# Unit vectors by whole tiles, and constant products into an unread PSUM bank beside HGRN2

## What was changed

The unit vectors: instead of summing q's and k's squares into four rows per pair of tiles, taking the root in rows of four and spreading it by products, each of the four 128x544 tiles is squared, summed and spread at once by one product with a block matrix of ones (`blk64`), rooted as a whole tile by ScalarE, and multiplied by VectorE. Only beta is still spread from rows. LANES is rewritten: key pages go four steps to a main step, value pages three, and the unit vectors beside HGRN2's last part. New are calls of `warm`: f32 products of the identity with a 128x512 tile of constants, into banks 4 or 2, that nothing reads: 8, 2, 2 and 2 beside HGRN2's prompt levels 4 to 7 (counted from 0), and 2 in each of seven steps of its last part.

```diff
@@ -256,6 +256,11 @@
 
         def mm(out, lhsT, rhs, start, stop):
             return nc.tensor.matmul(out, lhsT, rhs, start=start, stop=stop, skip_group_check=True)
+
+
+        def warm(b, n):
+            for _ in range(n):
+                mm(bank(b), ident, lev[:, 0:4, :].rearrange("p a b -> p (a b)"), True, True)
 
         def tr(out, in_, k):
             return nc.tensor.transpose(out, in_, ident[0:k, 0:k])
@@ -380,9 +385,9 @@
         g_A = carve(PROJ, base + 2176, 2176)
         g_N = carve(PROJ, base + 2 * 2176, 2176)
         g_QK = carve(PROJ, base + 3 * 2176, 2176)
-        g_sq = carve(XN, 2 * DH, 2, T)
+        g_sqs = [carve(XN, 2 * DH + i * T, T) for i in range(3)]
         g_kb = carve(XN, 2 * DH, 2, T)
-        g_norm = XN[0:H, 1216:1216 + T], SC[0:H, 8528:8528 + T]
+
 
         m = Carver(XN, 4 * T)
         t_tok = m(512)
@@ -1442,7 +1447,7 @@
                 yield
             yield
             pe.wait_ge(S("satt_o"), 1)
-            pe.wait_ge(S("g_beta"), 6)
+            pe.wait_ge(S("g_beta"), UNITS + 2)
             pick = ident.rearrange("p (g e h t) -> p g e h t", e=2, h=H, t=TS)
             for e in range(2):
                 for c_ in range(2):
@@ -1651,80 +1656,67 @@
         def half(ap, j):
             return ap[:, j * HT:(j + 1) * HT]
 
-        def spread_norm(pe, n):
-
-            hp, kind = n % 2, n // 2
-            src = rows[:, 2, :] if kind == 2 else g_norm[kind]
-            for j in range(2):
-                last = mm(bank(5 + j)[:, 0:HT], pairsel[0:H, hp, :], half(src, j), True, True)
-            last.then_inc(S("rows_spread"), 1)
+
+
+        UNITS = 4
+        UNIT_STEPS = 9
+
+        def unit_of(n):
+            return (gq, gk)[n // 2][:, n % 2, :]
 
         def unit_tensor(pe):
-            yield
-            for x in range(2):
-                pe.wait_ge(S("satt_pt_out"), 5)
-                pe.wait_ge(S("g_sq"), x + 1)
-                if x:
-                    pe.wait_ge(S("g_root"), 1)
-                for hp in range(2):
+            for x in range(UNIT_STEPS):
+                n = x - 1
+                if 0 <= n < UNITS:
+                    if n == 0:
+                        pe.wait_ge(S("satt_pt_out"), 5)
+                    else:
+                        pe.wait_ge(S("g_root"), 2 * n - 1)
+                    pe.wait_ge(S("g_sq"), n + 1)
                     for j in range(2):
-                        last = mm(bank(5 + j)[0:H, 0:HT], headsel[:, hp, :], half(g_sq[:, hp, :], j), hp == 0, hp == 1)
-                last.then_inc(S("g_sum"), 1)
+                        last = mm(bank(5 + j)[:, 0:HT], blk64, half(g_sqs[n % 3], j), True, True)
+                    last.then_inc(S("g_sum"), 1)
+                elif x in (5, 7):
+                    if x == 5:
+                        pe.wait_ge(S("g_root"), 2 * UNITS - 1)
+                    else:
+                        pe.wait_ge(S("g_beta"), UNITS + 1)
+                    for j in range(2):
+                        last = mm(bank(5 + j)[:, 0:HT], pairsel[0:H, x // 7, :], half(rows[:, 2, :], j), True, True)
+                    last.then_inc(S("rows_spread"), 1)
                 yield
+
+        def unit_scalar(s):
+            for x in range(UNIT_STEPS):
+                n = x - 2
+                if 0 <= n < UNITS:
+                    s.wait_ge(S("g_sum"), n + 1)
+                    for j in range(2):
+                        last = A.activation(half(g_sqs[n % 3], j), two(5)[j], ACT.Ln, bias=eps)
+                    last.then_inc(S("g_root"), 1)
+                    s.wait_ge(S("g_root"), 2 * n + 1)
+                    A.activation(g_sqs[n % 3], g_sqs[n % 3], ACT.Exp, scale=-0.5).then_inc(S("g_root"), 1)
+                if x < UNITS:
+                    if x == 3:
+                        s.wait_ge(S("g_beta"), 1)
+                    A.activation(g_sqs[x % 3], unit_of(x), ACT.Square).then_inc(S("g_sq"), 1)
                 yield
-            pe.wait_ge(S("g_root"), 3)
-            for n in range(6):
-                if n:
-                    pe.wait_ge(S("g_beta"), n)
-                spread_norm(pe, n)
-                yield
-                yield
-
-        def unit_scalar(s):
-            def squares(x):
-                if x:
-                    s.wait_ge(S("g_sum"), x)
-                for hp in range(2):
-                    last = A.activation(g_sq[:, hp, :], (gq, gk)[x][:, hp, :], ACT.Square)
-                last.then_inc(S("g_sq"), 1)
-
-            squares(0)
-            yield
-            yield
-            for x in range(2):
-                s.wait_ge(S("g_sum"), x + 1)
-                for j in range(2):
-                    last = A.activation(half(g_norm[x], j), two(5)[j][0:H, :], ACT.Ln, bias=eps[0:H, :])
-                last.then_inc(S("g_root"), 1)
-                if x == 0:
-                    squares(1)
-                    yield
-                    yield
-            s.wait_ge(S("g_root"), 2)
-            for x in range(2):
-                last = A.activation(g_norm[x], g_norm[x], ACT.Exp, scale=-0.5)
-            last.then_inc(S("g_root"), 1)
-            yield
-            for _ in range(12):
-                yield
 
         def unit_vector(v):
-            for _ in range(5):
-                yield
-            for n in range(6):
-                yield
-                hp, kind = n % 2, n // 2
-                v.wait_ge(S("rows_spread"), 2 + n + 1)
-                for j in range(2):
-                    if kind == 0:
-                        last = V.scalar_tensor_tensor(half(gq[:, hp, :], j), half(gq[:, hp, :], j), SCALE, two(5)[j], ALU.mult, ALU.mult)
-                    elif kind == 1:
-                        last = tt(half(gk[:, hp, :], j), half(gk[:, hp, :], j), two(5)[j], ALU.mult)
-                    else:
-                        v.wait_ge(S("g_beta"), 4)
+            for x in range(UNIT_STEPS):
+                n = x - 2
+                if 0 <= n < UNITS:
+                    v.wait_ge(S("g_root"), 2 * n + 2)
+                    V.scalar_tensor_tensor(unit_of(n), unit_of(n), SCALE if n < 2 else 1.0, g_sqs[n % 3], ALU.mult, ALU.mult)\
+                        .then_inc(S("g_beta"), 1)
+                elif x in (6, 8):
+                    hp = x // 8
+                    v.wait_ge(S("rows_spread"), 2 + hp + 1)
+                    v.wait_ge(S("g_beta"), UNITS)
+                    for j in range(2):
                         tt(half(g_kb[:, hp, :], j), half(gk[:, hp, :], j), two(5)[j], ALU.mult)
                         last = tt(half(gv[:, hp, :], j), half(gv[:, hp, :], j), two(5)[j], ALU.mult)
-                last.then_inc(S("g_beta"), 1)
+                    last.then_inc(S("g_beta"), 1)
                 yield
 
 
@@ -2102,6 +2094,8 @@
                     last.then_inc(S("tail_w"), 1)
                 if i + 1 < NT:
                     turn(i + 1)
+                if run == 0 and i < 4:
+                    warm(2, 2)
                 yield
                 pe.wait_ge(S("tail_tok_out"), 5 * run + i + 1)
                 if gdn:
@@ -2130,6 +2124,8 @@
                         r = slice((h % 2) * 64, (h % 2) * 64 + 64)
                         last = mm(bank(tail_s_st[run][h // 2])[r, :], t_tok[0:w, h * 64:(h + 1) * 64], vm_of(run)[0:w, h * 512:(h + 1) * 512], True, True)
                     last.then_inc(S("tail_st"), 1)
+                if run == 0 and i < 3:
+                    warm(2, 2)
                 yield
 
         t_rt = sm(2, NS)
@@ -2355,6 +2351,8 @@
                         m_ += 1
                     if j:
                         n += 1
+                    if w == P and j >= 4:
+                        warm(4, 8 if j == 4 else 2)
                     yield
             yield from tail_tensor(pe, 0, h_att_of, h_k1[:, 0], h_q1[:, 0], proj[:, C_HI:C_HI + 2, :], None, None)
 
@@ -2460,7 +2458,7 @@
                 ex = hl(g_p1[:, i % 4, :], w)
                 A.activation(ex, ex, ACT.Exp).then_inc(S("g_exp"), 1)
                 if i < 4:
-                    s.wait_ge(S("rows_spread"), 8 + i + 1)
+                    s.wait_ge(S("rows_spread"), 4 + i + 1)
                     A.activation(half(g_logd[:, i // 2, :], i % 2), bank(3 + 4 * (i % 2))[:, 0:HT], ACT.Copy).then_inc(S("rows_spread_out"), 1)
             s.wait_ge(S("rows_spread_out"), 4)
             link(A.activation(g_kbg, g_logd, ACT.Exp), "s")
@@ -2879,8 +2877,8 @@
             yield from hgrn
 
 
-        LANES = "m".join(["pp"] + ["pppp", "ppp"] * 9 + ["ppp"] + ["ppn"] * 3 + ["pp"] + ["ppu"] * 7 + ["ppuu"] * 5
-                         + ["pp"] * 5 + ["p"])
+        LANES = "m".join(["pp"] + ["pppp"] * 14 + ["ppp"] * 3 + ["p", "p", "pn", "pn", "n", "pp", "pp", "pp"] + ["ppp"] * 5
+                         + ["pppu"] * 4 + ["ppu", "ppu"] + ["u"] * 3 + ["pp", "p"])
 
         def lanes(main, pages_, unit, norm):
             steps = {"m": main, "p": pages_, "u": unit, "n": norm}
```

## The program it belongs to

```python
def l2_norm(x, eps=1e-6):
    return x * lax.rsqrt(jnp.sum(x * x, axis=-1, keepdims=True) + eps)

def moba_sample(...):                      # keys and values of 8 sequences, paged through page_table
    ...
    gate = jnp.einsum('bqhd,bnhd->bhqn', q, kmean)
    _, idx = lax.top_k(gate, n_sel)
    ...
    p = jax.nn.softmax(sc.astype(jnp.float32), axis=-1)
    o = jnp.einsum('bhqnk,bhqnkd->bhqd', p_sel, vs) + jnp.einsum('bhqk,bkhd->bhqd', p_own, own_v)

def gla_chunked(q, k, v, log_f, s0):       # HGRN2
    def step(S, inp):
        qc, kc, vc, gc = inp
        bcum = jnp.cumsum(gc, axis=1)
        ...
        att = jnp.einsum('blhk,bshk,blshk->blsh', qc, kc, dec)
        o = (jnp.einsum('blsh,bshv->blhv', att, vc)
             + jnp.einsum('blhk,bhkv->blhv', qc * jnp.exp(bcum), S))
        S = (jnp.exp(b_last[:, 0])[..., None] * S
             + jnp.einsum('bshk,bshv->bhkv', kc * jnp.exp(b_last - bcum), vc))
        return S, o

def gdn_mixer(qkv, z, beta_raw, a_raw, conv0, s0, conv_w, a_log, dt_bias, norm_w):
    ...
    q = l2_norm(q.reshape(b, L, GDN_HEADS, GDN_DK)) * GDN_DK ** -0.5
    k = l2_norm(k.reshape(b, L, GDN_HEADS, GDN_DK))
    ...
    o, s1 = gated_delta_chunked(q, k, v, beta, log_g, s0)   # uses k*beta and v*beta
```

## Baseline

| | before |
|---|---|
| median of three runs | 1516.91 us (1513.17 to 1518.27) |
| profiled execution, its own time | 1517.02 us |
| its span | 1515.3 us |
| granted TensorE clock, mean | 0.907 |
| TensorE busy | 1358.2 us (90%) |
| VectorE busy | 658.7 us (43%) |
| ScalarE busy | 467.9 us (31%) |
| GpSimd busy | 442.6 us (29%) |

### One profiled run, no edit

How to read it: one execution, slowest core, us unless ns; L and a number is a source line. 1 busy time by engine, 2 the same in 40 slices (tenths; PEclk the granted TensorE clock), 3 DMA queues, 4 the chain that set the end, 5 groups by cost and what they waited for, 6 DMA issues and landing times.

```text
span 1515.3 us, 24848 instructions
## 1 busy us (share of the span) xinstructions
PE 1358.2 (90%) x10080; PEld 1184.4 (78%) x10080; DVE 658.7 (43%) x1104; ACT 467.9 (31%) x769; POOL 442.6 (29%) x370
## 2 busy tenths in 40 slices
PE   5997999889767976888989898989899999989999
PEld 4997987656554556787879784439899999989998
DVE  4569944254665236653242924310763333330003
ACT  3322244254233014123345423203532222222221
POOL 5424431323103402003525050003234433434330
PEclk8998999879757556998969999999999999999999
DMA  4222230346306630003333040451223223222321
GB/s 122 79 62 70 74 114 1 118 147 192 106 0 196 183 111 1 1 7 119 112 113 98 29 167 22 169 185 56 70 76 93 84 86 96 84 77 77 91 64 60
DMA packets 177556, 136.85 MB, mean 90 GB/s; under 512 B 15011, under 2 KB 165972, under 8 KB 177442
## 3 DMA queue, kind: packets, MB, share of 16 engines
q1 hardware_dynamic: 167906, 113.85, 24.8%
q0 software_dynamic: 7200, 20.23, 4.4%
q10 hardware_dynamic: 2336, 1.18, 0.3%
HBM read 127.27 MB, written 7.96 MB: 89 GB/s over the span
## 4 chain that ended last, share of the span: by engine, by line
PE 75%; DVE 15%; ACT 4%; issue 2%; DMA 2%; POOL 1%; SPq 1%; DVEq 0%; POOLq 0%; ACTq 0%
PE PS L258 69%; PE PS L261 6%; DVE PROJ L1746 2%; DVE SC L626 1%; DVE PROJ L626 1%; DVE XN L887 1%; DVE XT L626 1%; DVE XN L626 1%; POOL W_LO L242 1%; DMA W_scratch<-in_cache_moba_v 1%; DVE PROJ L1747 1%; DVE XN_parts L878 1%; DVE RSQ L885 0%; DVE OM L1595 0%; DMA PROJ<-in_x_sample 0%
## 5 line engine op out<-in xcount | busy, mean ns | idle before, releaser
L242 POOL TENSOR_TENSOR W_LO<-W,W_HI 128x1024 fp32r<-128x1024 f32 (+1 forms) x130 | 317.3, 2445 | 797.8 <-ACT W_HI L233 797.8
L258 PE MATMUL PS<-XN_parts,W_HI 128*128 128x272 f32 x1184 | 341.9, 289 | 0.0
L258 PE MATMUL PS<-OM_parts,W_HI 128*128 128x272 f32 x960 | 279.0, 291 | 0.0
L258 PE MATMUL PS<-SC_parts,W_HI 128*128 128x272 f32 (+2 forms) x832 | 246.7, 296 | 14.7 <-POOL W_LO L242 13.5
L258 PE MATMUL PS<-SC_parts,W_LO 128*128 128x272 f32 (+2 forms) x832 | 243.1, 292 | 0.0
L258 PEld LDWEIGHTS PS<-XN_parts,W_HI 128*128 128x128 f32 x1184 | 224.6, 190 | 0.0
L258 PE MATMUL PS<-OM_parts,W_LO 128*128 128x272 f32 x704 | 203.9, 290 | 0.0
L233 ACT ACTIVATE W_HI<-W 128x1024 fp32r<-128x1024 f32 (+1 forms) x130 | 134.1, 1041 | 207.5 <-PE PS L258 207.5
L258 PEld LDWEIGHTS PS<-OM_parts,W_HI 128*128 128x128 f32 x960 | 183.2, 191 | 0.1
L258 PEld LDWEIGHTS PS<-SC_parts,W_HI 128*128 128x128 f32 x832 | 159.3, 191 | 19.3 <-POOL W_LO L242 12.5
L258 PEld LDWEIGHTS PS<-SC_parts,W_LO 128*128 128x128 f32 x832 | 159.1, 191 | 0.0
(11 more groups left out here) (375 smaller groups left out, 2259.6 us busy)
## 6 DMA issues: line engine op xcount, KB each, us to landing
W<-in_w_gu SPq DMA_DIRECT2D x44, 512.0 KB, 3.7
W<-in_w_in SPq DMA_DIRECT2D x30, 512.0 KB, 3.6
W_scratch<-in_cache_moba_k SPq DMA_DIRECT2D x64, 128.0 KB, 2.7
W_scratch<-in_cache_moba_k POOLq DMA_DIRECT2D x64, 128.0 KB, 2.6
W_scratch<-in_cache_moba_v SPq DMA_DIRECT2D x64, 128.0 KB, 2.1
W_scratch<-in_cache_moba_v POOLq DMA_DIRECT2D x64, 128.0 KB, 2.8
W<-in_w_xkv SPq DMA_DIRECT2D x16, 512.0 KB, 3.5
W<-in_w_down SPq DMA_DIRECT2D x16, 512.0 KB, 3.6
```

The lines of the kernel that those rows point to most:

```text
L242: nc.gpsimd.tensor_tensor(hi_lo(n)[1], raw_chunk(n), hi_lo(n)[0].bitcast(F32), ALU.subtract).then_inc(S("weights_split"), 1)
L258: return nc.tensor.matmul(out, lhsT, rhs, start=start, stop=stop, skip_group_check=True)
```

## Forecast, written ahead of the run

It took TensorE's order of work, its low clock and the incoming cache pages to bound the stage's end; gains of 9 us (tail) and 6 us (GDN's first matrices) led to 1502 us, range 1485 to 1526.

## On the chip

The kernel now needs 2.0% more time.

The changed kernel takes 1543.9 us (1542.08 to 1551.46, four runs) against 1515.04 us for the kernel before (1512.83 to 1518.27, four runs): the ratio is 1.0198, with a 95% interval of 1.0158 to 1.0239. It is slower by about 29 us. The profiled span grew from 1515.3 to 1542.4 us. A few executions of these kernels, of the kernel before too, fell into a slower state (1923.56 us at a mean granted clock of 0.629, for one) and are left out of every time and ratio here.

A forecast was written before the change was run, and what follows sets the result against it.

The forecast's parts named there:

- the tail: End of HGRN2's last part: with the pages sooner, it was to end near 542 us instead of 551, a gain of 9.
- The start: First value product, behind HGRN2's levels: put near 461 us.
- the pages: Value pages beside HGRN2's last part: one every 2.3 us, so 28 behind four slots need about 64 us, last near 525.
- the steps behind them: After the last value page: five HGRN2 steps at full clock, about 17 us, up to the tail's end.
- a gain of 6 us in GDN's first matrices: After the tail: these matrices (24.56 us) should run at the high clock for half their length, a gain of 6.
- The clock as the limit: From HGRN2's fifth level on: chain on TensorE at the low clock, 51.1 us of pieces, about 25.5 at full clock.
- The other side: HGRN2's end: page waits keep TensorE sparse, clock falls, products at 1.87 us lie on the path; 1540 us; slower 0.24.
- The unit vectors: Beside HGRN2's last part: they cost ScalarE more table loads, but it idles there; no size given.

## Review

### Why the prediction was wrong

The prediction expected a gain of 15 us, to 1502 us (1485 to 1526); the kernel lost 29, at 1543.9 us. The main cause of the loss is the new order of the steps, not the constant products. With the page steps in the order of the kernel before, products and new unit vectors kept, the kernel took 1520.95 us (1.0040 of the kernel before, 1.0016 to 1.0063); with the new order kept and the products taken out it took 1541.27 us (1.0196), near the 1543.9 us of the whole change. Both undone, with the new unit vectors left, it took 1516.11 us (1.0013, 0.9990 to 1.0037).

In the prediction's own terms, the tail was to end near 542 us: the first value product near 461, 64 us of pages, and 17 us for five HGRN2 steps behind the last page. It ended at 577.46 (564.23 and 13.23), 35.4 us later. The start was mis-sized by 4 us, the pages by 16, the steps behind them by 15.5; a gain of 6 us in GDN's first matrices did not come either.

**The pages: short by 16 us.** The prediction took 64 us, 2.3 us a page times 28, as the time that the pages would need once the clock was up. They took 79.8 us. The pace itself was right: GpSimd needs 2.29 us to issue a page and 2.26 us to read its four page numbers, and its 14 pages took 65.4 us from the first issue to the end of the last. What the 64 us left out are the two ends: 6.6 us from the first value product until GpSimd's first slot came free, and, after the last issue at 537.0 us, the landing and the last products to 544.9, with four constant products between them. With constant page numbers in place of the table reads, the pages took 66.2 us and the kernel 1533.2 us.

**The clock as the limit: true of a part of the stretch, and worth little.** The prediction read TensorE's low clock beside its busy time as what slowed the pages' stretch. In the kernel before, the chain did run on TensorE for 38 us of it, but the queues stood close behind: GpSimd's 14 pages took 74.2 us there and 65.4 where it waited for nobody, so a faster TensorE could shorten the stretch by some 9 us (an estimate from these two). The runs bear this out. With pages in the old order the stretch took 76.6 us with the products, at a mean granted clock of 0.89, and 77.4 without them, at 0.74; the kernel before took 83.1, at 0.66. In the changed order it was 79.8 us with the products, at 0.76, and 77.2 without them, at 0.63.

**The start of the pages: right in kind, short in size.** They were put at 461 us and began at 465.10 instead of 453.15. From the start of HGRN2's level 4 to the first value product it was 7.0 us before and 18.8 after. The order makes 4.5 us of this (11.5 without the products), the eight products beside level 4 the other 7.3. No page can be asked for while the four slots are full, so what goes in front of the first value product delays the pages behind it.

**What is left behind the pages: named, but at half its size and not set against the kernel before.** The five steps were to take about 17 us at full clock, to the end of the tail, a figure for which the prediction named no row. They took 32.5: 12.5 us of products at a clock near 1.00, 6.8 us of waiting for VectorE, which the prediction left out, and 13.23 us for MoBA's output and the sample step, at half clock as before. Before, only 1.4 us lay between the last page and that piece, now 19.3, because the tail's steps used to run beside the pages. Three pages to a main step instead of two could bring the pages little sooner; it held the tail back. A kernel without products that began the pages early, as before, and took three to a step had 72.5 us of pages, 32.0 us behind the last one, and took 1535.37 us. The opposite, pages late but spread to the tail's end, had 4.9 us there and took 1534.15 us. So either way of placing the pages costs some 18 to 19 us on the median against the 1516.11 us of the old order without products, and the whole new order 25.2. The two do not add up, and they are not clean halves: the first leaves more of the tail behind than the changed order does, and the second has the changed order of the key pages too, which costs some 4 us ahead of level 4 (165.3 to 168.3 us from the stage's first product to level 4 in four profiles, 162.3 to 165.2 in the four with the old key order). The prediction had no term for that.

**The clock gained, and lost again.** The products did raise the granted clock, to 0.98 at 450 to 460 us, where the run without them had 0.82. But at 480 to 500 us, between waits of up to 3.5 us for pages, it stood at 0.55 and 0.50, the 1.2 GHz level. The Trainium skill, "TensorE: Matmul & The Clock Gate", section "HAM oscillation — how this bites in real kernels", describes such a case, products that keep waiting for transfers and fall back to the low clock each time. This trace agrees in that the clock fell among such waits. The gain of 6 us in GDN's first matrices, for which the clock was to hold past the tail, did not come: after a wait of 6.8 us for VectorE the clock was at 0.50 from 560 us on, and these matrices took 24.57 us against 24.56.

**The other side, in the prediction's own words, had the right time by the wrong road.** It gave 1540 us for the case that page waits keep TensorE sparse, the clock falls and the products lie on the path at 1.87 us each. Waits and clock came as said, but the products are not the loss: their rows add up to 27.4 us, 0.98 us each instead of 1.87, and taking them out of the changed kernel moved the median by 2.6 us. In the old order they cost 4.8 us (1520.95 against 1516.11). In the profiles they add 7 to 8 us ahead of the first page in either order; why less of this arrives in the medians is not settled, as the part from the sample step to the end alone varies by some 8 us between executions of the same instructions.

**The unit vectors** were rightly taken as no burden: ScalarE's extra table loads fell into its idle time, and alone they leave the time as it was.

### What to carry to other kernels

When work is fed by transfers through a small ring, treat the stretch as a conveyor whose length the transfers set: ask when its first piece is taken and what remains after its last one, and lay other work beside it to the very end. Taking more pieces per step from a conveyor that is already the limit only moves the other work behind it. A busy engine at a low clock isn't proof that the clock is the limit of a whole stretch; see what the feeding queue would need if it waited for nobody, and put nothing in front of the first piece.

### What was not expected of the hardware

In the changed kernel TensorE counted as busy for 10.00 of 10 us at 590 to 600 us and still had the clock at 0.50, on products with four rows of weights or with 64x128 tiles; the window with the eight 128x512 products of level 4, as busy, had 0.98. In the kernel before, three such windows in a row, 490 to 520 us, were fully busy at 0.50. Busy time by itself does not tell the clock.

Reading four page numbers into registers took GpSimd 2.26 us per page, as long as issuing the page's four transfers (2.29). With constants in their place the four issues took 2.12 us, and the whole kernel about 11 us less (1533.2 against 1543.9 us).
